# Dilated queries copied by residue on GpSimd, and six shared PSUM banks in attention

## The chip, the cores and the metric

The kernel runs on the 8 cores of one Trainium2 chip, each on 2 of the 16 batch elements, with no traffic between cores. The metric is device time in microseconds (us) of the slowest core.

## What is computed

One decoder layer on x of 16 x 2048 x 1024: a half-step SwiGLU feed-forward (FFN), a token mixer of two branches, and a second FFN, each behind a modulated RMS norm. The change touches the first branch of the mixer, a dilated sliding-window attention in three groups of four heads of width 64:

```
ATT_GROUPS = ((128, 1), (512, 4), (2048, 16))   # (window, dilation) per head group
aq = rms_norm(aq, q_norm_g) * (64 ** -0.5)      # norm over the 64 of a head
ak = rms_norm(ak, k_norm_g)
# query t attends t, t-d, t-2d, ..., t-window; the sequence splits into d interleaved subsequences,
# blocks of 128 queries see the previous and the current block of 128 keys
s = einsum(q, k) + bias (ALiBi);  e = exp(s - m);  o = (e / sum e) v
# the three groups are then mixed by their softmax denominators
```

rms_norm(x) is x / sqrt(mean(x^2) + 1e-6) times a gain. The second branch is a chunked gated linear attention (GLA) of 4 heads.

## The kernel before

All activations of one batch element stay in SBUF: h (the residual, float), u (the normed input, channels on partitions, bf16), and `arena`, one bf16 buffer that FFN, attention, GLA and merge divide in turn. Per batch element the parts run in this order: FFN 1, attention, GLA, merge and output projection, FFN 2. Weights are loaded by SyncE's queue into two float buffers `stg`, cast to bf16 by GpSimd into four slots `wb` (or parts of the arena), and used by TensorE (PE).

**Attention.** `STAGES` lists six stages: for each pair of heads (`ch`) the groups with dilation 16, 4 and 1 (`gi` 2, 1, 0). A stage has 8 `qk` jobs (4 quarters of 512 tokens, queries and keys; 8 matmuls of 512 columns each), 4 `v` jobs (32 matmuls of 128 columns, tokens as weights, read at the group's stride), and then its cores: `sc` jobs (scores), `pv` jobs (weighted values) and accumulator drains. For each `qk` job:

- ScalarE squares the PSUM bank to bf16 (`sq`), PE sums over each head's 64 rows by a matmul with a block matrix of ones (`sum`, tile `bd_bf`), ScalarE takes the logarithm and the exponential with -0.5 (`rstd`, into a float buffer of the ring `r32`), and VectorE multiplies bank, gain and that buffer into the bf16 query or key buffer in the arena (`qkn`, line 1362 with tiles `arena<-ps,smallT,tmp`). After that the PSUM bank is free.
- An `sc` job is built of `steps_of(gi)`. At dilation 16 it is four pairs of matmuls with 128 query columns; at dilation 4 and 1 two pairs, of 256 columns, or 128 in the last pair of a subsequence. The two matmuls of a pair are the two heads, on partitions 0 to 63 and 64 to 127, into two banks. Keys are the weights and queries the moving operand, both taken at the dilation's stride:

```
r = mm(bank("sc", b, st, m, i)[:, o:o + nq * P], kb[st % 2][prt, toks(dil, r0, n0)],
       qb[st % 2][prt, toks(dil, r0, n0, nq * P)], True, True)
```

`toks(dil, r, n, cnt)` is the slice from r + dil * 128 * n with step dil. Per batch element there are 8 `sc` jobs of dilation 16 and 16 each of dilation 4 and 1. Then VectorE adds the ALiBi bias (`bias`, line 1362 with tiles `tmp<-cst,ps`), ScalarE exponentiates (`ex`), PE multiplies with the values (`pv`), and VectorE copies or adds the result to the accumulator (`drain`, lines 1512 and 1354).

**What sets the order.** The order of every engine's jobs and the place of every buffer are fixed when the kernel is built. `lay_out` names the jobs with their durations, what they follow (`after`), which buffers of a ring they take (`takes`) and free (`frees`), and `Planner.run` plays them through: at each step the job that can start first is taken. Dense projections come from a stream with a look-ahead of 10 jobs. `EARLY` lets some kinds of job count as if they could start earlier. The engines then execute these lists in order, each with its own semaphore waits. In attention, before the change, the ring `d` (projections, banks 0 to 2) has three of the eight PSUM banks, `sum` one (3), `sc` two (4, 5) and `pv` two (6, 7). FFN and merge use `lo` (0 to 3); the first norm's transposes use `hi` (4 to 7).

Line 914 is PE's matmul helper, 1172 ScalarE's, 1354, 1358, 1359 and 1362 are VectorE's, and 1669 is GpSimd's cast of weights.

Of the kernel before, what the change touches and what calls it, by code (L numbers as in the profile page):

```python
# [145 lines left out]
class Planner:  # L146
# [6 lines left out]
    EARLY = dict(tr=3.0, bias=0.6, qkn=0.6, T=0.6)  # L153
# [18 lines left out]
    def run(self):  # L172
# [55 lines left out]
        while done < total:  # L228
            best = None
            for e in self.LAG:  # L230
# [11 lines left out]
                for j, c in cand:  # L242
# [4 lines left out]
                    if e == "ACT" and c == 0 and self.SETS.get(j.name[0], table) != table:  # L247
                        early = self.TABLE
# [39 lines left out]
def lay_out():  # L288
# [9 lines left out]
    pl.ring.update(xs=tmp[4:], bt=tmp[0:2] + tmp[4:6], r32=tmp[2:4], af=tmp[4:], et=[tmp[0], tmp[2]], bk=[tmp[1], tmp[3]],  # L298
# [180 lines left out]
    def attention(b):  # L479
# [3 lines left out]
        def stage_dense(st):  # L483
# [4 lines left out]
            for quarters in ((0, 1, 2), (3,)):  # L488
                for nm in "qk":
                    for ts in quarters:  # L490
                        k = (b, st, nm, ts)
                        dense(("qk",) + k, 8 * MM, u_ready(1, b, ts), takes=[("d", ("qk",) + k)], weights=[("qk", b, ch, gi, nm)])
                        J("ACT", ("sq",) + k, 0.5, [("qk",) + k], takes=[("sq", ("sq",) + k)])
                        J("PE", ("sum",) + k, MM, [("sq",) + k], takes=[("sum", ("sum",) + k)], frees=[("sq",) + k])
                        J("ACT", ("rstd",) + k, 1.3, [("sum",) + k], takes=[("r32", ("r32",) + k)], frees=[("sum",) + k])
                        J("DVE", ("qkn",) + k, 0.65, [("rstd",) + k] + (ended if st == 0 else []) +
                          ([("sc", b, st - 2, m, 1) for m in range(len(steps_of(STAGES[st - 2][1])))] if st > 1 else []),
                          frees=[("qk",) + k, ("r32",) + k])
            for vq in range(4):
# [3 lines left out]
                      takes=[("d", ("v",) + k)], weights=[("wv", b, ch, gi)])  # L503
# [3 lines left out]
        def core(st):  # L507
            ch, gi = STAGES[st]
            n = len(steps_of(gi))
            for m in range(n):  # L510
                k = (b, st, m)
                for hh in range(2):
                    J("PE", ("sc",) + k + (hh,), 0.13, [("qkn", b, st, nm, ts) for nm in "qk" for ts in range(4)] +
                      [("sc", b, st, m - 1, 1) if m else None, ("sc",) + k + (0,) if hh else None],
                      takes=[("sc", ("sc",) + k + (i,)) for i in range(2)] if hh == 0 else [])
# [12 lines left out]
                if g is not None:  # L528
                    for hh in range(2):
# [6 lines left out]
                        J("DVE", ("drain", b, st, g, hh), 0.93 if gi == 2 else 0.95, [("pv",) + k] + before, frees=[("pv", b, st, g, hh)])  # L536
# [149 lines left out]
def emit(nc, pl, first):  # L686
# [29 lines left out]
    with es:  # L716
# [28 lines left out]
                 "nsq nln nrr nmul uact udve sq rln rstd qkn vact vdve bias ex drain ones aln aexp afin gd "  # L745
# [20 lines left out]
            xs=lambda l, b, tt: turned(l, b, tt) if l else ev["ps"]("turn", l, b, tt), bt=lambda *k: ev["ex"](*k), r32=lambda *k: ev["qkn"](*k),  # L766
# [143 lines left out]
        def _(eng):  # L910
# [20 lines left out]
            for job in pl.order["PE"]:  # L931
# [77 lines left out]
                elif kind == "sc":  # L1009
                    b, st, m, hh = k  # L1010
                    if hh == 0:
                        for i in range(2):
                            gone(q, "sc", b, st, m, i)
                        for ts in range(NTS):
                            q.wait_ge(*ev["qkn"](b, st, "q", ts))
# [152 lines left out]
        def _(eng):  # L1168
# [22 lines left out]
            for job in pl.order["ACT"]:  # L1191
# [53 lines left out]
                elif kind == "rstd":  # L1245
# [3 lines left out]
                    act(r32[:], bank("sum", *k), AF.Ln, kst[:, 0:1], 1.0 / 64).then_inc(ev["rln"].add(*k), 1)  # L1249
# [100 lines left out]
        def _(eng):  # L1350
# [14 lines left out]
            eng.memset(kst[:, 1:2], 1.0)  # L1365
            eng.memset(kst[:, 2:3], math.log(128.0 ** -0.5))
# [17 lines left out]
            ts_(qg, qg, 0.125, None, ALU.mult).then_inc(ev["setup"].add(), 1)  # L1384
            for job in pl.order["DVE"]:
# [242 lines left out]
        def _(eng):  # L1628
# [12 lines left out]
            for job in pl.order["POOL"]:  # L1641
                kind, k = job[0], job[1:]
                if kind == "cast":
# [26 lines left out]
                    r.then_inc(ev["cast"].add(*w), 1)  # L1670
                elif kind == "ones":
# [127 lines left out]
```

## Time and profile before

| | |
|---|---|
| median of 3 runs | 3265.55 us (3264.86 to 3289.79) |
| the profiled execution | 3264.08 us |
| its span, slowest core (5) | 3262.5 us |
| spans of the 8 cores | 3251.2 to 3262.5 us |
| PE, VectorE, ScalarE, GpSimd busy | 96%, 45%, 33%, 26% |
| first attention (core 5) | 543 to 771 us |
| second attention (core 5) | 2121 to 2361 us |

The rows further down are of core 5 in this one execution. Times count from its first instruction. Busy time of a matmul runs from its start to its modelled end, and since matmuls overlap in the pipeline, the time that one costs is read from its start to the start of the next.

### The profile page before, as it was taken

The numbers are of one execution on the slowest core, as the hardware profiler recorded it, in microseconds if no ns is written. First come the engines' busy times: TensorE is split into PE (matmuls) and PEld (weight loads), VectorE is DVE, ScalarE is ACT, GpSimd is POOL, SyncE is SP. The second block draws the span as 40 slices with busy tenths as digits, with TensorE's granted clock in tenths as the row PEclk, the third lists the DMA queues.
The fourth block names the chain that finished last, engine by engine and source line by source line (L and its number), as shares of the span: only waits on it lengthen the run. The fifth ranks groups of instructions, "written<-read, shape, count | busy, mean of one in ns | idle before, by whom it ended". The sixth has DMA issues, their size and how long they took to land.

```text
span 3262.5 us, 51268 instructions; the slowest of 8 cores (3251.2 to 3262.5 us)
## 1 busy us (share of the span) xinstructions
PE 3146.1 (96%) x17924; PEld 1559.5 (48%) x17924; DVE 1463.2 (45%) x2237; ACT 1090.1 (33%) x1822; POOL 862.5 (26%) x798
## 2 busy tenths in 40 slices
PE   4999999999999999999999999999999999999999
PEld 2444444556644444444444444455566444444444
DVE  2334334667643542333343324457766444434233
ACT  4311035677642331110330111467766232301101
POOL 1333241113424352231130241000144244512310
PEclk8999999999999999999999999999999999999999
DMA  9543473212115663241560251221211355602511
GB/s 268 159 141 115 132 211 87 60 47 79 53 59 161 169 191 87 78 129 52 175 207 1 78 168 33 58 60 40 80 53 56 106 145 180 199 8 77 162 39 78
DMA packets 360543, 348.94 MB, mean 107 GB/s; under 512 B 76050, under 2 KB 332600, under 8 KB 360296
## 3 DMA queue, kind: packets, MB, share of 16 engines
q1 hardware_dynamic: 359584, 345.17, 35.4%
q8 instruction: 153, 2.51, 0.3%
q14 instruction: 94, 0.77, 0.1%
q10 hardware_dynamic: 712, 0.49, 0.1%
HBM read 312.05 MB, written 16.80 MB: 101 GB/s over the span
## 4 chain that ended last, share of the span: by engine, by line
PE 86%; ACT 4%; issue 3%; DMA 2%; DVE 2%; SPq 1%; POOL 1%; ACTq 0%; DVEq 0%; POOLq 0%
PE ps L914 86%; ACT tmp L1172 2%; ACT half L1172 1%; DMA stg<-ffn_w 1%; SPq L1706 1%; DVE arena L1362 1%; ACT L1172 1%; DMA stg<-w_mod 1%; POOL arena L1657 1%; DVE arena L1354 1%; DVE tmp L1358 0%; ACT u L1172 0%; PE ps L979 0%; DMA u<-tmp 0%; DMA y<-h 0%
## 5 line engine op out<-in xcount | busy, mean ns | idle before, releaser
L914 PE MATMUL ps<-u,wb 128*128 128x512 bf16 (+1 forms) x4480 | 1029.0, 380 | 27.2 <-DVE arena L1362 20.3
L914 PE MATMUL ps<-u,arena 128*128 128x512 bf16 x4032 | 896.3, 380 | 8.6 <-ACT half L1172 4.2
L1172 ACT ACTIVATE half<-ps 128x512 bf16<-128x512 f32 x512 | 301.3, 595 | 1389.2 <-PE ps L914 1381.4
L914 PE MATMUL ps<-arena 128*128 128x512 bf16 (+4 forms) x3688 | 728.9, 357 | 5.6 <-DVE arena L1362 2.5
L914 PEld LDWEIGHTS ps<-u,wb 128*128 128x128 bf16 (+1 forms) x4480 | 427.2, 98 | 552.0 <-issue 61.5
L1354 DVE TENSOR_TENSOR arena<-ps,half 128x512 bf16<-128x512 f32 x352 | 243.2, 691 | 878.1 <-PE ps L914 861.9
L914 PEld LDWEIGHTS ps<-u,arena 128*128 128x128 bf16 x4032 | 393.5, 98 | 486.2 <-issue 20.4
L1354 DVE TENSOR_TENSOR h<-ps,h 128x512 f32<-128x512 f32 x576 | 397.9, 691 | 318.6 <-PE ps L914 317.4
L1669 POOL CAST wb<-stg 128x1024 bf16<-128x1024 f32 (+1 forms) x286 | 292.2, 1049 | 936.9 <-PE ps L914 794.8
L914 PEld LDWEIGHTS ps<-arena 128*128 128x128 bf16 (+1 forms) x3688 | 333.7, 100 | 373.5 <-issue 25.4
L1657 POOL TENSOR_TENSOR arena<-stg,gsh 128x512 bf16<-128x512 f32 x176 | 218.5, 1276 | 803.4 <-PE ps L914 762.4
L1669 POOL CAST arena<-stg 128x1024 bf16<-128x1024 f32 x144 | 147.7, 1054 | 323.5 <-DMA stg<-ffn_w 203.2
L914 PE MATMUL ps<-wb,u 128*128 128x128 bf16 (+1 forms) x2560 | 216.3, 243 | 7.2 <-DVE arena L1362 5.1
L1172 ACT ACTIVATE tmp<-ps 128x512 f32<-128x512 f32 x192 | 113.9, 597 | 308.9 <-PE ps L914 306.8
L914 PEld LDWEIGHTS ps<-wb,u 128*128 128x128 bf16 x2560 | 191.8, 111 | 35.1 <-issue 20.4
L1172 ACT ACTIVATE tmp<-h 128x1024 bf16<-128x1024 f32 x96 | 101.1, 1054 | 198.8 <-DVE h L1354 129.6
L1685 POOL TENSOR_SCALAR arena<-arena,tiny 128x256 bf16<-128x256 f32 x120 | 116.9, 986 | 173.2 <-DVE arena L1362 97.1
L914 PE MATMUL ps<-arena,wb 128*128 128x512 bf16 x640 | 158.7, 379 | 2.3 <-ACT tmp L1172 2.2
L1362 DVE SCALAR_TENSOR_TENSOR tmp<-cst,ps 128x512 f32<-128x512 f32 (+1 forms) x160 | 98.3, 651 | 66.8 <-PE ps L914 58.5
L1172 ACT ACTIVATE tmp<-tmp 128x512 f32<-128x512 f32 x176 | 111.0, 630 | 17.0 <-ACT tmp L1172 1.1
L914 PE MATMUL ps<-wb,arena 128*128 128x512 bf16 x512 | 111.7, 379 | 0.0
L1362 DVE SCALAR_TENSOR_TENSOR arena<-ps,smallT,tmp 128x512 bf16<-128x512 f32 x96 | 72.0, 749 | 73.8 <-ACT tmp L1172 72.8
(84 smaller groups left out, 1718.6 us busy)
## 6 DMA issues: line engine op xcount, KB each, us to landing
stg<-ffn_w SPq DMA_DIRECT2D x132, 1024.0 KB, 6.5
stg<-w_in SPq DMA_DIRECT2D x48, 1024.0 KB, 5.3
stg<-w_mod SPq DMA_DIRECT2D x28, 1024.0 KB, 6.5
stg<-w_in SPq DMA_DIRECT2D x52, 512.0 KB, 4.0
h<-x SPq DMA_DIRECT2D x32, 512.0 KB, 7.7
stg<-w_branch_gla SPq DMA_DIRECT2D x16, 1024.0 KB, 7.9
stg<-w_out SPq DMA_DIRECT2D x16, 1024.0 KB, 5.6
y<-h SPq DMA_DIRECT2D x32, 512.0 KB, 3.0
```

The lines of the kernel that those rows point to most:

```text
L914: return eng.matmul(out=out, lhsT=lhsT, rhs=rhs, start=start, stop=stop)
L1172: return eng.activation(out=out, in_=in_, func=func, bias=bias, scale=scale, accum_out=accum_out)
L1354: return eng.tensor_tensor(out=out, in0=in0, in1=in1, op=op)
L1362: return eng.scalar_tensor_tensor(out=out, in0=in0, scalar=s, in1=in1, op0=op0, op1=op1)
L1657: r = eng.tensor_tensor(out=w2buf[:, 2 * i + a, cs], in0=st[:, a * D + hf * TS:a * D + hf * TS + TS], in1=row_buf(l, b)[:, cs], op=ALU.mult)
L1669: r = eng.tensor_copy(out=slot(w)[:, o:min(o + D, size)], in_=st[:, o:min(o + D, size)])
L1685: eng.tensor_scalar(out=Sbf[:, cc % 8, :], in0=T_[cc % 2], scalar1=ebl[:, s % 3, c4:c4 + 1], scalar2=None, op0=ALU.mult).then_inc(ev["S"]. ...
L1706: eng.dma_start(out=pstage[FIRST.index(t)], in_=view(w_mod, t * 256, 256)).then_inc(landed[f"a{t}"].add(), 16)
```

## The change

**Queries by residue.** In the groups with dilation 4 and 16, VectorE's `qkn` job of a query quarter now writes the scaled query, still in token order and in float, back into its `r32` buffer, and GpSimd copies that to the bf16 query buffer, sorted by residue: all tokens with t mod d = 0 first, then those with t mod d = 1, and so on (new job `qrg`, 16 a batch element). Score matmuls then read 128 or 256 query columns that lie side by side in all groups. Keys and values stay as they were. The wait for the last scores that used the buffer (stage - 2) moves from `qkn` to `qrg` for these queries. The ring `r32` gets a third buffer.

**Banks.** Projections, sums and scores share banks: ring `att` of six (0 to 5) for `qk`, `sum` and `v`; the scores' ring has banks 3 to 5, of which a job takes two. GLA keeps ring `d`.

**Planner.** `EARLY` loses `bias` and `qkn`; the ScalarE table term is for `silu`, `tha` and `thb` alone; the durations that the planner assumes for scores and drains are others.

**Constants.** The root is taken of the sum plus 64 * 1e-6 without the factor 1/64, so queries come out with their 1/8; the key gain is multiplied by 8 instead of the query gain by 0.125.

```diff
+def regrouped(st, nm):
+
+    return nm == "q" and DIL[STAGES[st][1]] > 1
+
+QRG = 0.62
...
-    EARLY = dict(tr=3.0, bias=0.6, qkn=0.6, T=0.6)
+    EARLY = dict(tr=3.0, T=0.6)
...
-                    if e == "ACT" and c == 0 and self.SETS.get(j.name[0], table) != table:
+                    if j.name[0] in ("silu", "tha", "thb") and table != 1:
                         early = self.TABLE
...
-    pl.ring.update(lo=banks[:4], hi=banks[4:], d=banks[:3], sum=banks[3:4], sc=banks[4:6], pv=banks[6:8],
+    pl.ring.update(lo=banks[:4], hi=banks[4:], d=banks[:3], att=banks[:6], sc=banks[3:6], pv=banks[6:8],
...
-r32=tmp[2:4]
+r32=tmp[2:4] + tmp[7:]
...
-                        J("DVE", ("qkn",) + k, 0.65, [("rstd",) + k] + (ended if st == 0 else []) +
-                          ([("sc", b, st - 2, m, 1) for m in range(len(steps_of(STAGES[st - 2][1])))] if st > 1 else []),
-                          frees=[("qk",) + k, ("r32",) + k])
+                        spent = (ended if st == 0 else []) + (
+                            [("sc", b, st - 2, m, 1) for m in range(len(steps_of(STAGES[st - 2][1])))] if st > 1 else [])
+                        if regrouped(st, nm):
+                            J("DVE", ("qkn",) + k, 0.65, [("rstd",) + k], frees=[("qk",) + k])
+                            J("POOL", ("qrg",) + k, QRG, [("qkn",) + k] + spent, frees=[("r32",) + k])
+                        else:
+                            J("DVE", ("qkn",) + k, 0.65, [("rstd",) + k] + spent, frees=[("qk",) + k, ("r32",) + k])
...
+                    nb = S // dil // P
...
                             r = mm(bank("sc", b, st, m, i)[:, o:o + nq * P], kb[st % 2][prt, toks(dil, r0, n0)],
-                                   qb[st % 2][prt, toks(dil, r0, n0, nq * P)], True, True)
+                                   qb[st % 2][prt, (r0 * nb + n0) * P:(r0 * nb + n0 + nq) * P], True, True)
...
-                    act(r32[:], bank("sum", *k), AF.Ln, kst[:, 0:1], 1.0 / 64).then_inc(ev["rln"].add(*k), 1)
+                    act(r32[:], bank("sum", *k), AF.Ln, kst[:, 3:4]).then_inc(ev["rln"].add(*k), 1)
...
+                    if regrouped(st, nm):
+                        r32 = t32("r32", *k)[:]
+                        stt(r32, bank("qk", *k), gain, r32, ALU.mult, ALU.mult).then_inc(ev["qkn"].add(*k), 1)
+                        continue
...
+                elif kind == "qrg":
+                    b, st, nm, ts = k
+                    dil = DIL[STAGES[st][1]]
+                    n = TS // dil
+                    q.wait_ge(*ev["qkn"](*k))
+                    first_ffn_read(q, b)
+                    if st > 1:
+                        scores_read(q, b, st - 2)
+                    eng.tensor_copy(out=qb[st % 2].rearrange("p (r i) -> p r i", r=dil)[:, :, ts * n:(ts + 1) * n],
+                                    in_=t32("r32", *k)[:].rearrange("p (i r) -> p r i", r=dil)).then_inc(ev["qrg"].add(*k), 1)
```

PE's order in the first batch element, from the last value projections of stage 3 (dilation 16) into the projections of stage 4 (dilation 4), before. `wb,u` x32 is a `v` job, `arena 128x128 x8` an `sc` job, `u,wb 128x512` one `qk` job for each 8, `half,bd_bf` a `sum`, `half,arena` a `pv` job:

```order
L914 MATMUL ps<-wb,u 128x128 x32
L914 MATMUL ps<-arena 128x128 x8
L914 MATMUL ps<-u,wb 128x512 x8
L914 MATMUL ps<-half,arena 128x128 x8
L914 MATMUL ps<-arena 128x128 x8
L914 MATMUL ps<-u,wb 128x512 x16
L914 MATMUL ps<-half,bd_bf 128x512
L914 MATMUL ps<-arena 128x128 x8
L914 MATMUL ps<-half,bd_bf 128x512
L914 MATMUL ps<-u,wb 128x512 x8
L914 MATMUL ps<-half,arena 128x128 x8
L914 MATMUL ps<-half,bd_bf 128x512
```

The same place in the changed kernel:

```order
L928 MATMUL ps<-wb,u 128x128 x64
L928 MATMUL ps<-u,wb 128x512 x8
L928 MATMUL ps<-half,arena 128x128 x6
L928 MATMUL ps<-arena 128x128 x8
L928 MATMUL ps<-u,wb 128x512 x8
L928 MATMUL ps<-half,bd_bf 128x512
L928 MATMUL ps<-u,wb 128x512 x8
L928 MATMUL ps<-arena 128x128 x8
L928 MATMUL ps<-half,bd_bf 128x512
L928 MATMUL ps<-u,wb 128x512 x8
L928 MATMUL ps<-half,arena 128x128 x8
L928 MATMUL ps<-half,bd_bf 128x512
```

A projection of stage 4 now stands ahead of the first score job, each later one has a score, a sum or a `pv` job between it and the next, and the second and third score jobs stand later; before, two projections in a row follow the third score job, and two sums and the fourth score job come behind them.

GpSimd's order from the end of the first FFN into the first attention, before (`wb<-stg` are casts of weights; the 14 run up to the end of attention's weights):

```order
L1669 CAST wb<-stg 128x1024 x32
L1674 MEMSET arena 128x16x64
L1675 MEMSET arena 128x16x64
L1669 CAST wb<-stg 128x1024 x14
L1669 CAST wb<-stg 128x128
L1669 CAST wb<-stg 128x1024 x8
```

The same place in the changed kernel (`arena<-tmp` are the query copies, 128x16x32 at dilation 16 and 128x4x128 at dilation 4):

```order
L1704 MEMSET arena 128x16x64
L1705 MEMSET arena 128x16x64
L1699 CAST arena<-tmp 128x16x32 x3
L1699 CAST arena<-tmp 128x4x128 x3
L1689 CAST wb<-stg 128x1024 x2
L1699 CAST arena<-tmp 128x16x32
L1689 CAST wb<-stg 128x1024 x3
L1699 CAST arena<-tmp 128x4x128
L1689 CAST wb<-stg 128x1024 x4
L1699 CAST arena<-tmp 128x16x32 x3
L1689 CAST wb<-stg 128x1024 x2
L1699 CAST arena<-tmp 128x16x32
```

The copies of three query quarters stand together and that of the fourth behind casts; the casts themselves keep their order.

## Rows read from the trace of the kernel before

**Rows 1.** Busy time, share of the span and instructions, whole program, from the page

```profile
PE 3146.1 (96%) x17924; PEld 1559.5 (48%) x17924; DVE 1463.2 (45%) x2237; ACT 1090.1 (33%) x1822; POOL 862.5 (26%) x798
```

**Rows 2.** Whom PE waited for: us, times, longest; 543 to 771, then 2121 to 2361

```profile
PE ps L914 <- DVE arena L1362: 13.4, 20, 2.2
PE ps L914 <- DVE tmp L1362: 1.1, 2, 0.9
...
PE ps L914 <- DVE arena L1362: 14.0, 19, 2.2
```

**Rows 3.** Timeline of PE and weight loads at score jobs: start us, us, what

```profile
578.60 1.16 PE L914 MATMUL ps<-arena 64*128 64x128 bf16 x8
579.69 2.21 PE L914 MATMUL ps<-wb,u 128*128 128x128 bf16 x32
581.84 1.15 PE L914 MATMUL ps<-arena 64*128 64x128 bf16 x8
...
581.83 0.65 PEld L914 LDWEIGHTS ps<-arena 64*128 64x128 bf16 x8
...
609.16 0.62 PE L914 MATMUL ps<-arena 64*128 64x256 bf16 x4
609.71 0.45 PE L914 MATMUL ps<-half,arena 128*128 128x128 bf16 x5
...
709.55 0.51 PE L914 MATMUL ps<-arena 64*128 64x256 bf16 x4
710.00 0.39 PE L914 MATMUL ps<-u,wb 128*128 128x512 bf16 x1
...
643.60 0.39 PE L914 MATMUL ps<-arena 64*128 64x256 bf16 x4
643.92 0.61 PE L914 MATMUL ps<-u,wb 128*128 128x512 bf16 x2
```

**Rows 4.** Score matmuls by shape, whole program: busy us, mean ns, idle before

```profile
L914 PE MATMUL ps<-arena 64*128 64x256 bf16 x216 | 28.4, 328 | 2.2 <-DVE tmp L1362 2.2
L914 PE MATMUL ps<-arena 64*128 64x128 bf16 x168 | 24.0, 386 | 0.0
```

**Rows 5.** Whom PE waited for while only projections run: 543 to 571, 2121 to 2161

```profile
PE ps L914 <- DVE arena L1362: 4.2, 5, 1.2
...
PE ps L914 <- DVE arena L1362: 5.0, 5, 1.2
```

**Rows 6.** Timeline of PE, then ScalarE, at one projection of the first stage

```profile
550.67 1.89 PE L914 MATMUL ps<-u,wb 128*128 128x512 bf16 x8
552.40 0.38 PE L914 MATMUL ps<-half,bd_bf 128*128 128x512 bf16 x1
...
552.66 0.60 ACT L1172 ACTIVATE half<-ps 128x512 bf16<-128x512 f32 x1 [0.20 <-PE ps L914]
553.93 0.63 ACT L1172 ACTIVATE tmp<-tmp 128x512 f32<-128x512 f32 x1
```

**Rows 7.** Busy time by stretch: PE, PEld, DVE, ACT, POOL, then granted clock (PEclk)

```profile
543.00:571.00 28.00, 22.13 (x97) 8.74 (x97) 10.82 (x17) 22.14 (x37) 2.88 (x3) 1.00 0.20 39
670.00:706.00 36.00, 31.81 (x248) 17.95 (x249) 22.52 (x31) 22.32 (x37) 3.12 (x3) 0.91 0.17 43
...
2263.00:2298.00 35.00, 30.49 (x257) 17.22 (x254) 22.29 (x30) 21.26 (x37) 2.93 (x3) 0.95 0.19 48
```

**Rows 8.** Timeline of PE, then VectorE, at the longest wait

```profile
685.54 3.57 PE L914 MATMUL ps<-u,wb 128*128 128x512 bf16 x8 [2.24 <-DVE arena L1362]
...
683.81 1.02 DVE L1512 COPY arena<-ps 128x512 f32<-128x512 f32 x1
684.68 0.72 DVE L1362 SCALAR_TENSOR_TENSOR arena<-ps,smallT,tmp 128x512 bf16<-128x512 f32 x1
```

**Rows 9.** GpSimd's smaller cast and VectorE's bias pass, whole program: busy us, mean ns

```profile
L1669 POOL CAST wb<-stg 128x512 bf16<-128x512 f32 x16 | 10.3, 644 | 34.9 <-PE ps L914 22.4 <-DMA stg<-w_branch_att 12.5
...
L1362 DVE SCALAR_TENSOR_TENSOR tmp<-cst,ps 128x512 f32<-128x512 f32 x120 | 77.9, 684 | 59.1 <-PE ps L914 51.7 <-ACT half L1172 6.8 <-DVE arena L1354 0.3
```

More of the change, by code:

```diff
@@ L294, in lay_out @@
     banks = [("bank", i) for i in range(8)]
-    pl.ring.update(lo=banks[:4], hi=banks[4:], d=banks[:3], sum=banks[3:4], sc=banks[4:6], pv=banks[6:8],
+    pl.ring.update(lo=banks[:4], hi=banks[4:], d=banks[:3], att=banks[:6], sc=banks[3:6], pv=banks[6:8],
                    c1=banks[3:5], c2=banks[5:6], c3=banks[6:8])
     tmp = [("tmp", i) for i in range(8)]
-    pl.ring.update(xs=tmp[4:], bt=tmp[0:2] + tmp[4:6], r32=tmp[2:4], af=tmp[4:], et=[tmp[0], tmp[2]], bk=[tmp[1], tmp[3]],
+    pl.ring.update(xs=tmp[4:], bt=tmp[0:2] + tmp[4:6], r32=tmp[2:4] + tmp[7:], af=tmp[4:], et=[tmp[0], tmp[2]], bk=[tmp[1], tmp[3]],
                    rs=tmp[4:6], sg=tmp[6:8], th=tmp[0:2], m2=tmp[2:4])
@@ L491, in stage_dense @@
                         k = (b, st, nm, ts)
-                        dense(("qk",) + k, 8 * MM, u_ready(1, b, ts), takes=[("d", ("qk",) + k)], weights=[("qk", b, ch, gi, nm)])
+                        dense(("qk",) + k, 8 * MM, u_ready(1, b, ts), takes=[("att", ("qk",) + k)], weights=[("qk", b, ch, gi, nm)])
                         J("ACT", ("sq",) + k, 0.5, [("qk",) + k], takes=[("sq", ("sq",) + k)])
-                        J("PE", ("sum",) + k, MM, [("sq",) + k], takes=[("sum", ("sum",) + k)], frees=[("sq",) + k])
+                        J("PE", ("sum",) + k, MM, [("sq",) + k], takes=[("att", ("sum",) + k)], frees=[("sq",) + k])
                         J("ACT", ("rstd",) + k, 1.3, [("sum",) + k], takes=[("r32", ("r32",) + k)], frees=[("sum",) + k])
-                        J("DVE", ("qkn",) + k, 0.65, [("rstd",) + k] + (ended if st == 0 else []) +
-                          ([("sc", b, st - 2, m, 1) for m in range(len(steps_of(STAGES[st - 2][1])))] if st > 1 else []),
-                          frees=[("qk",) + k, ("r32",) + k])
+                        spent = (ended if st == 0 else []) + (
[5 more added lines that the diff above has]
+                            J("DVE", ("qkn",) + k, 0.65, [("rstd",) + k] + spent, frees=[("qk",) + k, ("r32",) + k])
             for vq in range(4):
@@ L502, in stage_dense @@
                       ([("b", 0, b, f, 3) for f in range(16, 22)] if st == 0 else []),
-                      takes=[("d", ("v",) + k)], weights=[("wv", b, ch, gi)])
+                      takes=[("att", ("v",) + k)], weights=[("wv", b, ch, gi)])
                 J("DVE" if vq % 2 else "ACT", ("vc",) + k, 0.6 if vq % 2 else 0.49, [("v",) + k] + (ended if st < 2 else []) +
@@ L512, in core @@
                 for hh in range(2):
-                    J("PE", ("sc",) + k + (hh,), 0.13, [("qkn", b, st, nm, ts) for nm in "qk" for ts in range(4)] +
+                    J("PE", ("sc",) + k + (hh,), 0.13 if hh == 0 else 0.31 if gi == 2 else 0.2,
+                      [("qrg" if regrouped(st, nm) else "qkn", b, st, nm, ts) for nm in "qk" for ts in range(4)] +
                       [("sc", b, st, m - 1, 1) if m else None, ("sc",) + k + (0,) if hh else None],
@@ L535, in core @@
                             before = []
-                        J("DVE", ("drain", b, st, g, hh), 0.93 if gi == 2 else 0.95, [("pv",) + k] + before, frees=[("pv", b, st, g, hh)])
+                        J("DVE", ("drain", b, st, g, hh), (0.6, 0.99, 0.92)[gi], [("pv",) + k] + before, frees=[("pv", b, st, g, hh)])
             if gi == 0:
@@ L744, in emit @@
         names = ("ps setup smallT cact mca mcd mod modA modG gTc cast silu g hadd "
-                 "nsq nln nrr nmul uact udve sq rln rstd qkn vact vdve bias ex drain ones aln aexp afin gd "
+                 "nsq nln nrr nmul uact udve sq rln rstd qkn qrg vact vdve bias ex drain ones aln aexp afin gd "
                  "g1 g2 scan g3 g4 g5 qd kd gva gvd am kt T S s3 onl rs onm sg og tha thb ma mb2 mb").split()
@@ L1365, in _ @@
             eng.memset(kst[:, 1:2], 1.0)
+            eng.memset(kst[:, 3:4], 64 * EPS)
             eng.memset(kst[:, 2:3], math.log(128.0 ** -0.5))
@@ L1383, in _ @@
             ts_(negb, negb, -1.0, None, ALU.mult)
-            ts_(qg, qg, 0.125, None, ALU.mult).then_inc(ev["setup"].add(), 1)
+            ts_(kg, kg, 8.0, None, ALU.mult).then_inc(ev["setup"].add(), 1)
             for job in pl.order["DVE"]:
```

5 lines of the change are left out of this document (3 added, 2 removed).

## The prediction

> **What bounds the kernel now.** I read the busy shares first: the matmul engine is busy 3146.1 of 3262.5 us [rows 1], so time can only come from matmuls that run slower than they need, or from gaps between them. The list of who PE waited for, cut to the attention stretch of each batch element (543 to 771 us and 2121 to 2361 us), comes next: most of PE's waits there are for the VectorE line that scales a query or key projection out of PSUM, 13.4 us in 20 waits and 14.0 us in 19 [rows 2]. The reader should see that such a wait is not one for data. No matmul that follows reads that result yet; a projection waits because its PSUM bank (one of three) still holds an older projection. Then PE's timeline shows score matmuls of the same shape at three speeds [rows 3].
>
> **Part 1: score matmuls read queries that lie side by side.** Jobs start as follows [rows 3]. Dilation 16: eight 128-column matmuls from 578.60 to 579.69, 1.09 us. Dilation 4: four 256-column matmuls from 609.16 to 609.71, 0.55 us (the other at 709.55: 0.45, its last pair has 128 columns). Dilation 1: four of 256 from 643.60 to 643.92, 0.32 us. (The timeline names a merged group by its first shape.) The two heads of a pair run together. Eight matmuls of 512 columns take 552.40 - 550.67 = 1.73 us [rows 6], so 256 columns at full speed need 0.11, two pairs 0.22, and the other 0.10 of the 0.32 is the job's end. So a pair of 256 costs 0.11 us when queries lie side by side, and (0.55 - 0.1)/2 = 0.22 us with a step of four. At a step of 16 a pair of 128 costs (1.09 - 0.1)/4 = 0.25 us, where half of 0.11 would do.
> - Dilation 4, 32 jobs (16 a batch element): they now look like dilation 1. Half save 0.55 - 0.32 = 0.23 us; the others, with three quarters of the columns, 0.17. 16 x 0.23 + 16 x 0.17 = 6.4 us. Bounds: 0 (if the keys, still strided, set the pace) and 6.4.
> - Dilation 16, 16 jobs: the keys are still read as weights with a step of 16. The value projection does that too, 32 matmuls from 579.69 to 581.84, less 0.1: 0.064 us each. That gives a floor of 4 x 0.064 + 0.1 = 0.36 us. A ceiling is the time that the weight loads of such a job take now, 0.65 us [rows 3], plus 0.1. I take 0.44, nearer to the floor, since a load hides behind the matmul before it. Saved: 16 x (1.09 - 0.44) = 10.4 us, bounds 5.4 to 11.7.
>
> The counts agree with the grouped rows: 168 matmuls of 128 columns are 16 x 8 of dilation 16 and 40 that end a subsequence, at 386 ns in the mean against 328 ns for twice the columns [rows 4]. All of this is on PE, which bounds, so part 1 is worth 6.4 + 10.4 = **16.8 us**, bounds 5.4 to 18.1.
>
> A weighing that the sum does without: the dilation-4 rows show 0.22 us for a pair against 0.11 at unit step. The Trainium skill ("SBUF — State Buffer", section "Door 1: The DMA port swizzle") says that SBUF has lines of 16 bytes, that two hits to a line suffice, and that one can stride for free up to 8 bf16. By that a step of 4 costs nothing and part 1 would be 10.4 us. The trace disagrees, if the stride of the queries is what those rows show; the sum goes by the rows.
>
> **Part 2: six banks for projections, sums and scores.** Before, projections have three banks, sums one, scores two. The wait list of the first stretch of each attention (projections only) has 4.2 and 5.0 us of the 27.4 [rows 5]. There ScalarE is the partner to watch. Its three passes over a projection run from 552.66 to 553.93 + 0.63 = 554.56, 1.90 us [rows 6]. PE needs 552.40 - 550.67 = 1.73 us for eight matmuls and an eighth of that, 0.22, for the sum: 1.95 us. ScalarE keeps pace with only 0.05 us to spare, and is busy 22.14 of 28 us there with norm work besides [rows 7]. So of these 9.2 us I let two thirds go: 6.1 us. What is late next is ScalarE's reciprocal root.
>
> In the later stages ScalarE and VectorE have idle time (22.32 and 22.52 of 36 us busy, 670 to 706 [rows 7]). The worst wait is at 685.54: PE stood 2.24 us for a bank whose scaling (684.68, 0.72 us) was queued behind a 1.02 us accumulator copy [rows 8]. The order below shows what it becomes. Before, projections of the next stage start after the second score job, and three stand ahead of the first sum, so the fourth needs the bank of the first. Now they start before the first score job, and three further banks can take them. Of the remaining 27.4 - 9.2 = 18.2 us I let three quarters go, 13.7 us; the rest stays where a sum waits for its square or a score for its bank. Part 2: 6.1 + 13.7 = **19.8 us**. Bounds: 0 (every wait comes back as one for ScalarE) to 27.4.
>
> **Part 3: the clock.** In the stretch with the 2.24 us wait the granted clock is 0.91 over 36 us, and 0.95 over 35 us at the same place of the second element [rows 7]. So (1 - 0.91) x 36 = 3.2 us and 0.05 x 35 = 1.8 us of PE's work are lost right behind the longest waits. If these go, most of this goes. I take **3 us** of the 5; bounds -2 (new waits elsewhere trip it) to 5.
>
> **Part 4: what is added.** (a) 32 copies on GpSimd, 16 an element, each of 128x512, float to bf16. The nearest row is a cast of that size, 644 ns [rows 9]; the step in the read may make it twice that, 0.64 to 1.3 us. GpSimd is busy 3.12 of 36 us there [rows 7], so 20 to 40 us of it hide. The last copy of a stage is followed on PE by one projection of the keys and four value projections, 1.73 + 4 x 2.15 = 10.3 us at dilation 16, before a score needs it. Queued behind a copy are weight casts; before a copy stand casts whose slots are freed by PE jobs ahead of that projection, so they are open by then. Cost 0, bounds -1 to 4. (b) VectorE writes the same 128x512 to a float buffer: 0; the bank of a dilated query is now freed without waiting for old scores. (c) The reciprocal root's constant and the factor 8 on the key gain change no instruction of the loop: 0. One memset at the start: 0.1 us, hidden. (d) New waits from the changed order: a score job needs two banks of a ring that projections also fill, and the linear-attention part starts from other phases. Before, 80 score jobs had two banks of their own. I charge **3 us** (under 0.04 us a score job); bounds 0 to 12.
>
> **Sum.** -16.8 - 19.8 - 3 + 3 = -36.6 us. The profiled execution took 3264.1 us (span 3262.5 and 1.6 around it), 1.5 under the median of 3265.55. Against its own time: 3227.5; beside the median: **3229 us**, 1.1% faster. A measurement tells about 1% here, 32.7 us, that is a time of 3233. The forecast sits just beyond it.
>
> **Rivals.**
> - R1, ScalarE takes PE's waits. For: 1.90 against 1.95 us a projection [rows 6]. Against: the longest waits are behind VectorE copies [rows 8]. Then only 3 to 6 us of part 2 pay and the clock stays: 16.8 + 4 - 3 = 17.8 less, 3248 us.
> - R2, the change doesn't speed up the scores as it says, as the strided keys pace them. By bounds: dilation 4 saves 0, dilation 16 saves 5.4 to 10.4, the rest as forecast: 8 + 19.8 + 3 - 3 = 28 less, 3238 us. The SBUF rule above leads here too, by its dilation-4 half.
> - R3, more pays: the floor of part 1, nearly all of part 2 and all clock losses: 18 + 25 + 5 - 1 = 47 less, 3219 us.
> - R4, slower: the shared ring makes scores late. Each of the 80 score jobs then waits, on PE, for a bank whose holder is released by VectorE behind a bias pass: 684 ns [rows 9] and some 0.1 us around it, 0.8 x 80 = 64 us, so 64 - 36.6 = 27 more, 3293 us. It decides once the mean wait exceeds 36.6/80 = 0.46 us. For: VectorE works in order and is busy 22.52 of 36 us [rows 7]. Against: the order below puts a projection or sums between score jobs, and before, PE waited for the bias line only twice a stretch, 1.1 us [rows 2].
>
> **How the numbers follow.** Forecast 0.55 (3222 to 3240), R1 0.18, R2 0.09, R3 0.12, R4 0.06. Faster by over 1%: R3 whole and about four fifths of the forecast, 0.12 + 0.44 = 0.56. Slower: of R4 0.05. Within 1%: 0.39. The range leaves out the far half of R3, part of R1 and R4: 3212 to 3254 us.
>
> **What would show it.** Part 1: score jobs of dilation 4 start-to-next in 0.32 us and of dilation 16 in 0.36 to 0.5. If they stay above 0.5 and 0.7, R2 holds. Part 2: PE's waits for the scaling line in both stretches fall from 27.4 to under 10 us, without 10 us of new ones for ScalarE (R1) or for the bias line (R4). Part 3: no stretch of attention below 0.95. Part 4: copies of 0.6 to 1.3 us, and PE never waiting for one. The whole is wrong if the gain lies outside the two attention stretches, or if linear attention gives back over 5 us.

## The result and the profile after

| | before | changed |
|---|---|---|
| first comparison, median (12 runs each) | 3291.19 us (from 3264.86) | 3254.97 us (from 3249.03) |
| ratio, 95% interval | | 0.9895 (0.986 to 0.993) |
| second comparison, median (22 and 5 runs) | 3492.29 us (from 3263.08) | 3227.72 us (from 3223.74) |
| ratio, 95% interval | | 0.9876 (0.985 to 0.990) |
| profiled execution, median of its undisturbed cores | 3255.6 us (8 cores) | 3221.8 us (6 cores) |

The change makes the kernel 1.05% faster in one comparison and 1.24% in the other; I forecast 3229 against 3265.55, which is 1.1%. The ratios leave out slow runs, in which most cores of a die are far longer at a lower clock, whatever the kernel; without them the median of before in the second comparison is 3265.91 us. The time of the first comparison, 3254.97, lies 1 us outside the range that I gave, and the experiments trace that to a cause outside the change. In each of the eight runs of the changed kernel that the first ratio rests on, two or more cores were some 16 to 35 us longer than the median of the rest, and the metric is the slowest core. The trace of the changed kernel shows where. Busy time by stretch, core 3 (the slowest, span 3247.5 us):

```profile
core 3: us, PE busy (x) PEld busy (x) DVE busy (x) ACT busy (x) POOL busy (x), PEclk, DMA share, GB/s
70.00:233.00 163.00, 162.98 (x730) 70.86 (x728) 53.42 (x87) 37.53 (x61) 45.06 (x39) 0.81 0.37 116
```

and core 7 of the same execution (span 3223.8 us):

```profile
70.00:233.00 163.00, 162.56 (x886) 76.71 (x885) 57.98 (x98) 41.64 (x68) 56.59 (x50) 1.00 0.49 146
```

The reader should see that both are busy all the time and core 3 did 730 matmuls where core 7 did 886. Its granted clock is 0.81 of full speed there, between the two levels of 1.2 and 2.4 GHz (it is 0.81 in the windows 100 to 110 us and 200 to 210 us too), and (1 - 0.81) x 163 = 31 us of work are missing; in the end core 3 is 23.7 us longer than core 7. This is the first FFN, some 300 us ahead of the first matmul that the change moves. All that follows is therefore read from undisturbed cores, which have no such stretch: core 7 of the changed kernel, and medians over such cores.

Of PE's waits, first and second attention, core 7 (answers to [rows 2]):

```profile
PE ps L928 <- DVE tmp L1377: 3.4, 5, 1.4
PE ps L928 <- DVE arena L1377: 3.1, 3, 1.2
PE ps L928 <- ACT tmp L1187: 1.6, 1, 1.6
PE ps L928 <- ACT half L1187: 1.6, 2, 1.4
...
PE ps L928 <- DVE tmp L1377: 3.4, 5, 1.4
PE ps L928 <- DVE arena L1377: 3.3, 3, 1.2
PE ps L928 <- ACT u L1187: 2.3, 1, 2.3
PE ps L928 <- ACT half L1187: 1.4, 1, 1.4
```

Waits for the scaling line into the arena went from 13.4 + 14.0 to 3.1 + 3.3 us. `DVE tmp L1377` is now two things, the bias pass and the scaling of dilated queries: 1.1 became 3.4 an element. The waits for scaling as a whole thus lie between 6.4 and 13.2 us, where they were 27.4. The whole list of an attention stretch sums to 12.5 us in each element, where before it was 18.8 and 19.5. No wait for a residue copy is in it.

Timeline of PE at score jobs, core 7 (answers to [rows 3]; dilation 16, then 4, then 1):

```profile
577.65 0.47 PE L928 MATMUL ps<-arena 64*128 64x128 bf16 x8
578.05 1.90 PE L928 MATMUL ps<-u,wb 128*128 128x512 bf16 x8
...
600.92 0.41 PE L928 MATMUL ps<-arena 64*128 64x256 bf16 x4
601.26 0.82 PE L928 MATMUL ps<-u,wb 128*128 128x512 bf16 x3
...
640.12 0.39 PE L928 MATMUL ps<-arena 64*128 64x256 bf16 x4
640.45 0.82 PE L928 MATMUL ps<-u,wb 128*128 128x512 bf16 x3
```

Start to next start is 0.40, 0.34 and 0.33 us, where it was 1.09, 0.55 and 0.32 for jobs with the same columns. Grouped by shape (answers to [rows 4]):

```profile
L928 PE MATMUL ps<-arena 64*128 64x256 bf16 x216 | 23.4, 280 | 0.0
L928 PE MATMUL ps<-arena 64*128 64x128 bf16 x168 | 11.9, 231 | 0.0
```

The idle time in front of score matmuls, the last number, is 0.0 us in both rows: no score job waits for its two banks.

The copies on GpSimd, core 7 (what [rows 9] stood in for):

```profile
L1699 POOL CAST arena<-tmp 128x512 bf16<-128x512 f32 x32 | 35.7, 1124 | 94.8 <-DVE tmp L1377 94.8
```

What waits are left when only projections run is plain in the timeline of the first attention, PE and then ScalarE, core 7 (answers to [rows 6]):

```profile
555.42 1.89 PE L928 MATMUL ps<-u,wb 128*128 128x512 bf16 x8
557.47 0.38 PE L928 MATMUL ps<-half,bd_bf 128*128 128x512 bf16 x1 [0.15 <-ACT half L1187]
559.25 0.38 PE L928 MATMUL ps<-half,bd_bf 128*128 128x512 bf16 x1 [1.40 <-ACT half L1187]
561.23 1.07 PE L928 MATMUL ps<-u,wb 128*128 128x512 bf16 x4 [1.61 <-ACT tmp L1187]
...
555.34 1.50 ACT L1187 ACTIVATE u<-u,modT,Amod 128x512 bf16<-128x512 bf16 x2
556.75 0.57 ACT L1187 ACTIVATE half<-ps 128x512 bf16<-128x512 f32 x1
557.23 0.67 ACT L1187 ACTIVATE tmp<-ps,tiny 128x512 f32<-128x512 f32 x1
557.99 0.63 ACT L1187 ACTIVATE tmp<-tmp 128x512 f32<-128x512 f32 x1
558.52 0.58 ACT L1187 ACTIVATE half<-ps 128x512 bf16<-128x512 f32 x1
```

Here ScalarE has no gap (two norm passes of 1.50 us stand among its squares and roots), and PE waits for its squares and its roots: the queue of projections has moved from the bank to ScalarE, as the prediction had it with "What is late next is ScalarE's reciprocal root".

How much of the gain is where? At some places of PE's order the work that stands ahead is the same in both kernels: just where the two orders part for the first attention (532.2 and 528.9 us), some way into linear attention (895.7 and 877.6 us), and such a pair around the second attention. Between them lie the same matmuls; below these are the same-work stretches. Before (core 5), then changed (core 7):

```profile
532.20:895.70 363.50, 341.82 (x2876) 210.79 (x2874) 245.24 (x376) 248.93 (x438) 87.71 (x90) 0.99 0.23 62
2098.50:2487.40 388.90, 366.77 (x2973) 222.40 (x2972) 255.29 (x386) 260.54 (x457) 90.03 (x92) 0.98 0.22 61
...
528.90:877.60 348.70, 332.57 (x2876) 210.23 (x2874) 244.69 (x377) 245.48 (x437) 105.52 (x106) 0.98 0.24 65
2080.70:2451.40 370.70, 354.51 (x2973) 220.27 (x2972) 254.86 (x387) 257.23 (x456) 107.90 (x108) 0.98 0.25 64
```

The same matmuls take 14.8 us less in the first element and 18.2 in the second, 33.0 us together. PE's idle time fell by 5.6 and 5.9 us (21.7 to 16.1, 22.1 to 16.2), its busy time by the rest. The granted clock (0.99 and 0.98, then 0.98 and 0.98) did not rise.

### The profile page after: what moved, and what is told of

Same layout as the page of the kernel before. It is cut to its first block, busy times and chain, and to the rows that moved or that the text cites. A ratio compares the mean times of both kernels' runs of the same rounds, so it can differ in the third digit from the quotient of the medians.

```text
span 3247.5 us, 51354 instructions; the slowest of 8 cores (3214.7 to 3247.5 us)
## 1 busy us (share of the span) xinstructions
PE 3149.0 (97%) x17924; PEld 1563.1 (48%) x17924; DVE 1464.4 (45%) x2238; ACT 1085.0 (33%) x1822; POOL 898.9 (28%) x830
## 4 chain that ended last, share of the span: by engine, by line
PE 91%; ACT 3%; issue 2%; DVE 2%; DMA 1%; SPq 0%; POOL 0%; ACTq 0%; DVEq 0%; POOLq 0%
PE ps L928 90%; ACT tmp L1187 1%; DMA u<-tmp 1%; PE ps L993 1%; ACT L1187 1%; ACT half L1187 0%; SPq L1758 0%; DVE tmp L1373 0%; ACT u L1187 0%; DVE arena L1369 0%; ACTq L1190 0%; DVE arena L1377 0%; DVE tmp L1377 0%; PE ps L1101 0%; DMA tmp<-gla_gate_up 0%
## 5 line engine op out<-in xcount | busy, mean ns | idle before, releaser
L928 PE MATMUL ps<-u,arena 128*128 128x512 bf16 x4032 | 910.3, 385 | 10.4 <-ACT half L1187 5.9
L928 PE MATMUL ps<-arena 128*128 128x512 bf16 (+4 forms) x3688 | 717.6, 350 | 8.5 <-DVE arena L1377 6.9
L1377 DVE SCALAR_TENSOR_TENSOR tmp<-cst,ps 128x512 f32<-128x512 f32 (+1 forms) x160 | 97.7, 647 | 34.5 <-PE ps L928 34.1
L1187 ACT ACTIVATE half<-tmp 128x512 bf16<-128x512 f32 (+1 forms) x160 | 90.8, 595 | 29.7 <-DVE tmp L1377 29.3
```

The source lines that it names most:

```text
L928: return eng.matmul(out=out, lhsT=lhsT, rhs=rhs, start=start, stop=stop)
L1187: return eng.activation(out=out, in_=in_, func=func, bias=bias, scale=scale, accum_out=accum_out)
L1377: return eng.scalar_tensor_tensor(out=out, in0=in0, scalar=s, in1=in1, op0=op0, op1=op1)
```

## The experiments

All ran beside the kernel before. The column "median core" is the median over undisturbed cores of the profiled execution; beside it stand 3255.6 us for before and 3219.8 us for the changed kernel run again. In such a median 3 us mean little: those of the changed kernel's two profiles are 3221.8 and 3219.8. The last column does the same with the spans of all runs behind the ratio: of each run the median of the cores within 15 us of its shortest, and of these the median over the runs, against 3219.1 us for the changed kernel run again (3219.0 in the first comparison, 3256.6 for before over 44 runs). It is steadier where there are more than two or three runs.

| run | ratio to before (95%) | median core, us | over the changed kernel | the same over all runs (number) |
|---|---|---|---|---|
| changed kernel again | 0.9876 (0.985 to 0.990) | 3219.8 | 0 | 0 (4) |
| copies alone | 0.9939 (0.992 to 0.996) | 3236.5 | +16.7 | +16.7 (2) |
| copies in token order, alone | 0.9983 (0.995 to 1.002) | 3252.6 | +32.8 | +32.6 (8) |
| banks and planner alone | 0.9927 (0.990 to 0.995) | 3233.3 | +13.5 | +14.1 (3) |
| copies at dilation 16 only | 0.9895 (0.988 to 0.991) | 3223.5 | +3.7 | +4.4 (3) |
| VectorE writes sorted | 0.9959 (0.992 to 1.000) | 3250.6 | +30.8 | +28.6 (6) |
| each copy three times | 1.0008 (0.998 to 1.004) | 3257.5 | +37.7 | +36.8 (6) |
| scores with two banks of their own | 0.9938 (0.992 to 0.996) | 3238.1 | +18.3 | +19.8 (4) |
| old order preferences | 0.9903 (0.985 to 0.995) | 3226.1 | +6.3 | +7.3 (6) |
| keys sorted too | 0.9879 (0.980 to 0.996) | 3225.9 | +6.1 | +7.1 (2) |
| bias preference kept | 0.9866 (0.981 to 0.992) | 3216.3 | -3.5 | -1.0 (8) |
| VectorE writes dilation 4 | 0.9929 (0.989 to 0.997) | 3229.0 | +9.2 | +11.6 (10) |

**The changed kernel again.** No edit.

> The changed kernel itself, unaltered, beside the kernel before on another occasion. Theory A (the blind number failed on its base, not on its difference: in the first comparison two cores ran most of the first FFN at a granted clock of 0.81, which nothing in the change touches): where no core shows such a stretch, 3225 to 3231 us, 34 to 38 us under before. Rival (the change itself brings the stretch at 0.81 about, so that it belongs to its time): 3249 to 3255 us again while before stays at 3265.

3227.72 us; its eight cores spanned 3214.2 to 3226.4 us, without any long stretch at a lower clock. Theory A held. The long stretch also came to other kernels, at other places. Cores 6 and 7 of "each copy three times" had it in the first FFN, and those two cores of "VectorE writes dilation 4" had it inside the first attention, after an undisturbed FFN. Busy time by stretch, core 7 of each:

```profile
70.00:233.00 163.00, 162.99 (x729) 70.84 (x728) 51.04 (x85) 36.80 (x60) 44.11 (x38) 0.81 0.37 118
```

```profile
570.00:731.00 161.00, 155.90 (x1287) 92.95 (x1286) 115.22 (x155) 110.43 (x191) 19.36 (x19) 0.81 0.18 48
```

So it isn't tied to this kernel. Nor to the change: in the later comparisons 33 runs of before took 3260 to 3270 us and none of their cores was below a mean clock of 0.988, while 11 took 3286 to 3308 us and each had two or more cores at 0.978 to 0.988 (in the one of 3286.70 us, cores 0 and 1 spanned 3279.8 and 3285.2 us and the others 3249.6 to 3258.9). The six runs of before at 3286 to 3295 us in the first comparison look the same; the spans of their cores are not on record. What sets it off stays open.

**The copies alone.**

```diff
-    EARLY = dict(tr=3.0, T=0.6)
+    EARLY = dict(tr=3.0, bias=0.6, qkn=0.6, T=0.6)
...
-    pl.ring.update(lo=banks[:4], hi=banks[4:], d=banks[:3], att=banks[:6], sc=banks[3:6], pv=banks[6:8],
+    pl.ring.update(lo=banks[:4], hi=banks[4:], d=banks[:3], sum=banks[3:4], sc=banks[4:6], pv=banks[6:8],
```

(with the old table rule and the old durations)

> The changed kernel with the banks, the ring of sums and scores and the planner's numbers of before; only the residue copies, the third buffer of r32 and the constants stay. Theory A (the two parts add up, 17 us from scores and some 20 us from bank waits): 15 to 20 us under before, score jobs of 0.40 and 0.31 us at dilation 16 and 4, PE's waits for the scaling line near 27 us as before. Rival (bank waits grow to fill what the scores free, or the copies free a bank earlier and so bring part of the bank gain alone): under 8 us or over 25 us.

19.1 us under before (3255.6 - 3236.5), inside what theory A gave; over all runs 20.8. Score jobs are 0.40 us at dilation 16 and 0.34 or, with a narrower last pair, 0.29 at dilation 4. PE's waits of the first attention, core 3:

```profile
PE ps L928 <- DVE tmp L1377: 8.6, 10, 1.5
PE ps L928 <- DVE arena L1377: 6.5, 12, 1.3
```

These two lines sum to 15.1 us, before 13.4 + 1.1 = 14.5: with the old banks the waits for scaling stay, now on both outputs.

**Copies in token order, alone.** Against the version above:

```diff
-    eng.tensor_copy(out=qb[st % 2].rearrange("p (r i) -> p r i", r=dil)[:, :, ts * n:(ts + 1) * n],
-                    in_=t32("r32", *k)[:].rearrange("p (i r) -> p r i", r=dil))
+    eng.tensor_copy(out=qb[st % 2][:, ts * TS:(ts + 1) * TS], in_=t32("r32", *k)[:])
...
-    qb[st % 2][prt, (r0 * nb + n0) * P:(r0 * nb + n0 + nq) * P]
+    qb[st % 2][prt, toks(dil, r0, n0, nq * P)]
```

> As the version with the copies alone (old banks, old planner numbers), but GpSimd copies the dilated queries in token order and the scores read them at the dilation's stride. Same jobs, same order; only the speed of the score matmuls and the stride of the copy's read differ. Theory A (the 19 us of the copies alone are the scores' 17 us on PE, and freeing a query's bank without the wait for old scores brings little): 0 to 4 us under before, and copies of 0.6 us. Rival (the earlier release and the third buffer bring a good part of it): 8 us or more under before.

3.0 us under before (4.9 over all runs, just past theory A's 4). Of the 19.1 us of the copies 3252.6 - 3236.5 = 16.1 us are thus the reading of the scores (15.9 over all runs); the detour over GpSimd as such, with its third buffer and earlier release, is worth the 3 to 5 us that are left. The copy itself shows what the stride in its read costs, 653 ns here against 1124:

```profile
L1699 POOL CAST arena<-tmp 128x512 bf16<-128x512 f32 x32 | 20.9, 653 | 114.2 <-DVE tmp L1377 114.2
```

**Banks and planner alone.**

```diff
-    return nm == "q" and DIL[STAGES[st][1]] > 1
+    return False
...
-    qb[st % 2][prt, (r0 * nb + n0) * P:(r0 * nb + n0 + nq) * P]
+    qb[st % 2][prt, toks(dil, r0, n0, nq * P)]
```

> The changed kernel without the copies: queries in token order, scores read them at the dilation's stride, VectorE writes them as before; six shared banks and the changed planner stay, and PE's order is that of the changed kernel. Theory A: 17 us over the changed kernel, some 18 us under before. Rival (the freed PE time is taken back by waits for VectorE and ScalarE, so scores are free): within 5 us of the changed kernel.

22.3 us under before, 13.5 over the changed kernel: between theory A's 17 and the rival's 5, nearer to A. Waits of the first attention, core 7:

```profile
PE ps L928 <- DVE arena L1377: 4.9, 5, 1.3
PE ps L928 <- DVE tmp L1377: 3.4, 6, 1.1
PE ps L928 <- ACT tmp L1187: 1.6, 1, 1.6
```

The two parts alone sum to 19.1 + 22.3 = 41.4 us; together they bring 35.8. So 5.6 us overlap; over all runs it is 20.8 + 23.4 - 37.5 = 6.7 us.

**Copies at dilation 16 only.**

```diff
-    return nm == "q" and DIL[STAGES[st][1]] > 1
+    return nm == "q" and DIL[STAGES[st][1]] == 16
```

(and scores of dilation 4 read with `toks` again)

> Only dilation-16 queries are sorted by residue; dilation 4 reads at stride 4 (8 bytes) as before. Theory A (a stride of 4 halves the speed of a score matmul): dilation-4 score jobs 0.55 and 0.44 us, 6 us over the changed kernel. Rival (a stride of 8 bytes is free, by the SBUF page of the Trainium skill, and something else made those jobs slow): 0.32 and 0.29 us and no difference in time.

The score job of dilation 4, timeline of core 6. PE's order is that of the changed kernel, and this is its job at 600.92 us:

```profile
597.84 0.62 PE L928 MATMUL ps<-arena 64*128 64x256 bf16 x4
598.39 1.90 PE L928 MATMUL ps<-u,wb 128*128 128x512 bf16 x8
```

It takes 0.55 us where the changed kernel takes 0.34; the next one, with a narrower last pair, 0.44 against 0.29. Over all 32 the median is 0.50 against 0.315 us. Less the 0.1 us that the prediction counts for a job's end, a pair of 256 columns costs 0.22 against 0.12 us, so a stride of 4 about halves the speed. Of what these matmuls read only the queries' stride differs between the two kernels, so it is the cause. That is against the rule of 16-byte lines in the Trainium skill ("SBUF — State Buffer", section "Door 1: The DMA port swizzle"), by which 8 bf16 could be strided free. The worth is smaller than the time on PE: 3.7 us of some 6. One profile would not tell that from nothing, but over all runs it is 4.4 us, and the runs of the two kernels don't overlap (3222.6 to 3224.0 against 3218.4 to 3219.8 us). Dilation 16 brings 3233.3 - 3223.5 = 9.8 us of its 11.

**VectorE writes sorted.** VectorE's `qkn` writes the arena directly, no copies:

```diff
+    stt(buf[st % 2].rearrange("p (r i) -> p i r", r=dil)[:, ts * n:(ts + 1) * n, :],
+        bank("qk", *k).rearrange("p (i r) -> p i r", r=dil), gain,
+        t32("r32", *k)[:].rearrange("p (i r) -> p i r", r=dil), ALU.mult, ALU.mult)
```

> VectorE writes the scaled dilated queries by residue itself (scattered bf16 writes at strides of 256 and 1024 bytes) and GpSimd copies nothing. Theory A (VectorE is in order and on the way to every bank, each scattered write costs it 0.2 to 0.3 us more, as the scattered accumulator copies of 1.03 us against 0.69 us suggest, and waits for the old scores hold it up): scaling of dilated queries takes 1.0 us, 2 to 8 us over the changed kernel. Rival (the write's stride is free and the copies were not needed): within 2 us of it.

Both were wrong in size: 30.8 us over the changed kernel. PE's order is unchanged. The scaling in the first attention, core 1, as shortest, median and longest in ns, and three of them in a row:

```profile
L1374 DVE SCALAR_TENSOR_TENSOR arena<-ps,smallT,tmp x48: 701/752/2691, 541.9 to 730.5; 128x512 bf16<-128x512 f32 x48
```

```profile
559.84 7.05 DVE L1374 SCALAR_TENSOR_TENSOR arena<-ps,smallT,tmp 128x512 bf16<-128x512 f32 x3 [2.43 <-ACT tmp L1184]
```

A scattered write takes 2.47 to 2.69 us, not 1.0; all 32 sorted ones do, of both dilations. I had taken the price from an accumulator copy in float, 1.03 us.

**Each copy three times.** The same copy, each behind the one before, and the event on the last.

> Each residue copy on GpSimd is made three times in a row (same data), so that it holds its buffer and the queue for 3.4 instead of 1.1 us. Theory A (the copies hide behind the key and value projections): within 4 us of the changed kernel. Rival (they are on the path to the first scores of a stage, or hold the ring of r32 so long that projections wait): 15 us or more over it, with PE or ScalarE waiting for the copies.

37.7 us over the changed kernel: the rival held, by more than it said. Waits of the first attention, core 5:

```profile
PE ps L928 <- DVE arena L1377: 9.5, 7, 1.8
PE ps L928 <- DVE tmp L1377: 5.6, 6, 2.5
PE ps L928 <- ACT half L1187: 5.2, 4, 1.8
PE ps L928 <- POOL arena L1702: 4.0, 3, 2.9
```

Only 4.0 us are waits for the copy itself. More comes the other way round: the copy holds its `r32` buffer, ScalarE is late with the next one and VectorE behind it, and PE waits for them. ScalarE's wait for the copies on the same core:

```profile
ACT tmp L1187 <- POOL arena L1702: 10.4, 6, 4.1
```

So 1.1 us hide, but 3.4 don't, and where between them it starts was not measured.

**Scores with two banks of their own.**

```diff
-    att=banks[:6], sc=banks[3:6]
+    att=banks[:4], sc=banks[4:6]
```

> As the changed kernel, but projections and sums share four banks and scores keep two of their own, so nothing but the sum's bank is pooled. Theory A (what pays is that projections can have the banks of scores when there are none): at least half of the bank gain is lost, 8 to 20 us over the changed kernel. Rival (pooling the sum's bank with the projections' is what pays): within 3 us of it.

18.3 us over the changed kernel, in theory A's 8 to 20. With the copies alone at +16.7, pooling the sum's bank without those of the scores brings nothing: what pays is that projections may have the scores' banks. (The planner made a new order for these rings, so the edit is the banks with the order that follows from them.)

**Old order preferences.** `EARLY` with `bias` and `qkn` at 0.6, the old table rule and drain durations.

> The changed kernel with the old order preferences (bias and scaling may count 0.6 us earlier, the old rule for ScalarE's table loads) and the old drain durations; the score durations stay. Theory A (the preferences matter by a few us only): within 8 us of the changed kernel. Rival (the banks pay only with the new preferences): 10 us or more over it.

6.3 us over: theory A, at its far side.

**Bias preference kept.**

```diff
-    EARLY = dict(tr=3.0, T=0.6)
+    EARLY = dict(tr=3.0, bias=0.6, T=0.6)
```

> As the changed kernel, but the planner again lets a bias pass count 0.6 us earlier. The planner's own model sees its plan 7 us shorter so. Theory A (the order preferences matter only through the order they happen to give, by a few us either way): within 8 us of the changed kernel on either side. Rival (dropping this preference is what makes shared banks pay): 10 us or more over it.

3.5 us under the changed kernel in the median core, and 3226.46 against 3227.72 us in the medians of runs. Over all runs it is 1.0 us, and the runs overlap (3216.3 to 3221.6 against 3218.4 to 3219.8 us): no difference is shown.

**Keys sorted too.** `regrouped` no longer asks for `nm == "q"`, and scores read keys side by side.

> Keys of the dilated groups are sorted on GpSimd too, so that the score matmuls' weights also lie side by side; 32 more copies of 1.13 us. Theory A (at 0.40 us for a dilation-16 job the weight loads are the rest above 0.32 us, so at most 16 x 0.08 = 1.3 us is to be had, and the last key copies of a stage stand nearer to its scores): score jobs of dilation 16 near 0.33 us, the time 0 to 12 us over the changed kernel. Rival (strided keys still cost): 3 us or more under it.

Timeline of PE, core 3: a dilation-16 job takes 0.33 us, like dilation 1.

```profile
575.31 0.40 PE L928 MATMUL ps<-arena 64*128 64x128 bf16 x8
575.64 1.90 PE L928 MATMUL ps<-u,wb 128*128 128x512 bf16 x8
```

But the time is 6.1 us over. So strided keys cost 0.07 us a job of dilation 16 as weights, 16 x 0.07 = 1.1 us, and 32 more copies cost more than that gives.

**VectorE writes dilation 4**, with the bias preference, meant to beat both.

> A version meant to beat the changed kernel: GpSimd sorts only the dilation-16 queries, VectorE writes the dilation-4 ones sorted itself (0.75 to 0.91 us in the version where VectorE wrote all of them), and the planner lets a bias pass count 0.6 us earlier. Theory A (half the copies go at next to no cost for VectorE, and the order is at least as good): 3218 to 3226 us, 2 to 8 us under the changed kernel. Rival (the scattered write and the old-score wait back on VectorE cost what the copies did): 3227 us or more.

9.2 us over, the rival's side. I had misread the version before: its writes of 0.75 to 0.91 us were keys and undilated queries. The sorted dilation-4 writes take 2.50 to 2.67 us here too.

## Why the prediction was right and where it failed

- **The base, wrong.** The step "3227.5 against its own time, beside the median 3229" carried the median of three runs over to a later measurement, and the range, 3212 to 3254, had no term for the chip granting some cores a clock of 0.81 for 160 us. The first comparison came out at 3254.97, 26 us over the forecast, with before at 3291.19, 26 us over the base that I used. The difference was nearly right, and in a comparison without such cores the time was 1 us off (3227.72).
- **Part 1, right in mechanism and size.** Jobs of 0.44 us were forecast at dilation 16 and 0.40 came; for 0.32 us at dilation 4, 0.34 came, and 0.29 with the narrower last pair. 16 x (1.09 - 0.40) = 11.0 and, at the medians 0.50 and 0.315, 32 x 0.185 = 5.9, so 16.9 us on PE against 16.8. Added up over the same-work stretches above, start to next start, score jobs took 43.9 us before and 27.7 after: 16.2 us. As time the reading of the scores is worth 16.1 us on the old banks but 13.5 on the new ones. That the two parts simply add up was the unsaid assumption, and it is 5.6 us too much.
- **Part 2, right in size together with (d), off inside.** The experiments put it at 22.3 us alone and 3236.5 - 3219.8 = 16.7 us on top of the copies, around the 19.8. Waits for the scaling line into the arena fell by 21.0 us to 6.4, as expected, but 7.7 us came back as waits for squares, roots, norm passes and the other VectorE output: the whole wait lists fell by 38.3 - 25.0 = 13.3 us. In the same-work stretches idle time fell by 11.5 us. A further part stands in no wait list. Idle time counts only from a sum's modelled end, 0.38 us behind its start, but the next matmul can start after 0.22; what it waits in between is hidden. Over the 96 sums the time up to the next start or the modelled end, whichever comes first, fell by 5.6 us (31.2 to 25.6). Before (core 5), then changed (core 7):

```profile
555.20 0.38 PE L914 MATMUL ps<-half,bd_bf 128*128 128x512 bf16 x1
555.56 1.89 PE L914 MATMUL ps<-u,wb 128*128 128x512 bf16 x8
...
549.38 0.38 PE L928 MATMUL ps<-half,bd_bf 128*128 128x512 bf16 x1
549.60 1.89 PE L928 MATMUL ps<-u,wb 128*128 128x512 bf16 x8
```

  In the first pair of lines the projection starts 0.36 us after the sum, in the second 0.22. That it waits for its bank there, too, is inferred; no run isolates it. 11.5 + 5.6 = 17.1 us stand against 19.8 - 3 = 16.8, new waits included.
- **Part 3, failed.** The granted clock over the two attention stretches was 0.99 and 0.98 before and is 0.99 and 0.98; nothing of the 3 us came. The low stretches moved: the clock fell right behind PE's waits of 559 to 563 us and no longer at 685, and the sign "no stretch of attention below 0.95" fails (0.92 over 528 to 571 us, 0.91 over 2106 to 2146). On core 7:

```profile
563.00:575.00 12.00, 11.74 (x110) 8.09 (x110) 2.10 (x3) 4.34 (x8) 3.92 (x4) 0.75 0.32 89
664.00:700.00 36.00, 33.59 (x314) 20.25 (x312) 27.49 (x40) 27.12 (x49) 6.84 (x7) 1.00 0.28 75
```

- **Part 4, right in (a), too dear in (d).** (a) Copies of 1.12 us in the mean lie in 0.64 to 1.3, and PE never waits for one; the cover is thinner than I wrote, as the tripled copy shows. (d) I charged 3 us for score jobs that wait and for linear attention's new phase. No score job waits, and behind the last score job, up to the end of the same-work stretch, PE idles 3.6 and 3.3 us where it idled 4.1 and 4.0. So this cost nothing that the trace shows. What did come anew are the waits for ScalarE that part 2 has.
- **The account.** In the same-work stretches 16.2 us (scores), 11.5 (idle time) and 5.6 (behind the sums) make 33.3 us, against the 33.0 by which the stretches got shorter; the clock gave nothing. The median cores differ by 33.8 us between the first profiles, 35.8 with the second one, and 37.5 over all runs. What lies between these numbers is not assigned: cores of one run differ by up to 12 us.
- **Rivals.** R1 fell: VectorE's part of the waits went. R2 fell with the job times. R4 fell: PE waits for bias and scaling of queries together are 3.4 us an element, not 32. R3's 47 us did not come.

The agreement of the sum is partly luck. Alone, each part is worth more than its term (19.1 us for 16.8, 22.3 for 19.8); together they lose 5.6 us to each other, and of the 3 us of clock nothing came. The forecast had neither the surplus nor the loss, and they happen to cancel to within the scatter.

## What to carry to other kernels

Read the speed of a matmul start to start against another of the same shape; its operand's stride can be the whole difference, and one copy on an idle engine buys it back, as long as the copy is short: here 1.1 us hid and three in a row did not. Banks that sit idle in one phase are worth more shared than owned, but two gains that fill the same gaps don't add up: measure each alone and both. And when the metric is the slowest of eight cores, compare spans core by core before a difference is believed.

## What the runs showed of the hardware

- In a score matmul a moving operand of bf16 with a step of 4 elements makes a job of two pairs of 256 columns take 0.55 us instead of 0.34, and a step of 16 makes a job of four pairs of 128 columns take 1.09 us instead of 0.40 (keys still strided in all four). Weights with a step of 16 cost 0.07 us in a job of eight.
- VectorE needs 2.5 to 2.7 us for a 128x512 write of bf16 scattered by residue, at 0.75 us in order. GpSimd needs 1.12 us to gather the same, at 0.65 us in order.
- Two cores ran for 161 to 163 us at a granted clock of 0.81 in three different kernels, in the first FFN twice and in attention once, while other cores of the same chip were at 1.00 in the first FFN.
